# Expert stage in pairs of rows: each batch's gelu, weighing, diagonals and sums begin in its own step

### What is the reference?

```python
def one(xb):                                    # 128 tokens
    q = (xb @ wq).reshape(t, 8, 2, 128)
    s = jnp.einsum('thpd,pkd->thpk', q, sub)
    sv, si = lax.top_k(s, 16)
    cand = (sv[:, :, 0, :, None] + sv[:, :, 1, None, :]).reshape(t, 8, 256)
    cv, ci = lax.top_k(cand, 16)
    e = (jnp.take_along_axis(si[:, :, 0], ci // 16, axis=-1) * 128
         + jnp.take_along_axis(si[:, :, 1], ci % 16, axis=-1))
    g = jax.nn.softmax(cv, axis=-1)
    a = jax.nn.gelu(jnp.einsum('td,thkd->thk', xb, pu[e]), approximate=False)
    return jnp.einsum('thk,thkd->td', g * a, pv[e])
```

### What does the change do?

All four dots of batch n come first in VectorE's step n. Gelu and weighing are done in two pairs of slots: the first pair right behind the dots, the second between the two halves of the step's units (halves by the cost model, `two_parts`). ScalarE makes the first pair's diagonals at the head of the step and the second pair's between the halves. TensorE adds the first pair between the halves and the second pair at the head of the next step. GpSimd gathers u and v of the same batch one behind the other, where v was one batch behind. The list of rows on VectorE is no longer shifted by a step. In a step, units of the next group up to the last scores or turn go ahead of a choice's part (`in_order`).

```diff
@@ -308,6 +308,13 @@
         room += 0.1
 
 
+def two_parts(units):
+
+    cost = [max(0.01, sum(costs(u))) for u in units]
+    cut = min(range(len(units) + 1), key=lambda k: (abs(sum(cost[:k]) - sum(cost[k:])), k))
+    return units[:cut], units[cut:]
+
+
 def not_ahead_of(u):
 
 
@@ -352,6 +359,13 @@
 LAST_IN_PLACE = [max(p for p in range(PAIRS) if in_place(tiles[0], p)) for tiles in GROUP_TILES]
 
 
+def in_order(fixed, spread):
+
+    wait = next((n for n in reversed(range(len(spread))) if spread[n][0] in ("scores", "turn")), -1) + 1
+    cut = next((n for n, u in enumerate(fixed) if u[0] in ("first", "second", "best", "found", "experts")), len(fixed))
+    return fixed[:cut] + spread[:wait] + fixed[cut:] + spread[wait:]
+
+
 def build_steps():
 
 
@@ -375,11 +389,11 @@
         for n, us in keys.items():
             fixed[n - first] += us
         spread, split, room = spread_out(with_first_keys(g + 1) if g + 1 < NG else [], first, fixed)
-        steps += [(first + n, fixed[n] + spread[n]) for n in range(len(fixed))]
+        steps += [(first + n, in_order(fixed[n], spread[n])) for n in range(len(fixed))]
         rows += split
     steps.append((TOTAL, []))
 
-    return steps, [() if tile_of(n) == PTILES else VECTOR_SETS[rows[min(n + 1, TOTAL - 1)]] for n in range(TOTAL)]
+    return steps, [() if tile_of(n) == PTILES else VECTOR_SETS[rows[n]] for n in range(TOTAL)]
 
 
 STEPS, ON_VECTOR = build_steps()
@@ -1268,18 +1282,17 @@
                     last = mm(bank("keys", x, p)[0:R, k * NK:(k + 1) * NK], q[:, k, 0:R], subT[:, k % 2, :], start=True, stop=True)
                 last.then_inc(f_mm, 1)
 
-            def expert(n):
-                if n == 0:
-                    return
-                n -= 1
+            def add_rows(n, pair):
+
                 x, M = tile_of(n), width(tile_of(n))
+                rows = (2 * pair, 2 * pair + 1)
                 if x == PTILES:
 
                     first, final = batch_in_tile(n) == 0, n == TOTAL - 1
-                    if first:
+                    if first and pair == 0:
                         pe.wait_ge(sum_taken, x)
                     for half in range(2):
-                        for j in range(NB):
+                        for j in rows:
                             if half == 0:
                                 pe.wait_ge(v_in[n % 2][j], 16 * (n // 2 + 1))
                                 pe.wait_ge(diags, TENSOR_ROWS[NB * n + j + 1])
@@ -1287,7 +1300,7 @@
                                       v_ring[:, n % 2, j, half * 512:(half + 1) * 512], start=first, stop=final)
                             if half == 1:
                                 last.then_inc(v_mm, 1)
-                    if final:
+                    if final and pair == 1:
                         for half in range(2):
                             pe.wait_ge(folded[half], 1)
                             mm(ps[0:M, half, :], idents[:, :], fold[:, half * 512:(half + 1) * 512], start=True,
@@ -1295,6 +1308,8 @@
                     return
                 mine = [j for j in range(NB) if j not in on_vector(n)]
                 for j in mine:
+                    if j not in rows:
+                        continue
                     opens = batch_in_tile(n) == 0 and j == mine[0]
                     closes = NB * n + j == tile_end(x) - 1
                     if opens and x:
@@ -1313,11 +1328,17 @@
                       smp_mem_probs=smp_mem_probs, smp_mem_mix=smp_mem_mix, gate=gate, out=out, turn_h=turn_h,
                       query=query, head_keys=head_keys, keys=keys)
             for n, units in STEPS:
-                for u in units:
+                early, late = two_parts(units)
+                if n:
+                    add_rows(n - 1, 1)
+                for u in early:
                     if u[0] in DO:
                         DO[u[0]](*u[1:])
-                if n is not None:
-                    expert(n)
+                if n is not None and n < TOTAL:
+                    add_rows(n, 0)
+                for u in late:
+                    if u[0] in DO:
+                        DO[u[0]](*u[1:])
 
 
         @block.scalar
@@ -1522,18 +1543,22 @@
                 A.add(fn(raised[0:R, hs].rearrange("p h k -> p (h k)"), shifted[0:R, hs].rearrange("p h k -> p (h k)"), ACT.Exp),
                       raised_ready, choice(x, p, *h))
 
-            def make_diag(n):
-                if n:
-                    x, M = tile_of(n - 1), width(tile_of(n - 1))
-                    act.wait_ge(c4_ready, n)
-                    if n >= 3:
-                        act.wait_ge(v_mm, TENSOR_ROWS[NB * (n - 2)])
-                    for j in range(NB):
-                        if j not in on_vector(n - 1):
-                            A.add(fn(diag[:, (n - 1) % 2, j, 0:M], (ident if M == P else idents)[:, :], ACT.Copy,
-                                     scale=c4[:, (n - 1) % 2, j:j + 1]), diags, TENSOR_ROWS[NB * (n - 1) + j + 1])
-
-            def expert(n):
+            def make_diag(n, pair):
+                M = width(tile_of(n))
+                act.wait_ge(c4_ready, 2 * n + pair + 1)
+                if n >= 2:
+                    act.wait_ge(v_mm, TENSOR_ROWS[NB * (n - 2) + 2 * pair + 2])
+                for j in (2 * pair, 2 * pair + 1):
+                    if j not in on_vector(n):
+                        A.add(fn(diag[:, n % 2, j, 0:M], (ident if M == P else idents)[:, :], ACT.Copy,
+                                 scale=c4[:, n % 2, j:j + 1]), diags, TENSOR_ROWS[NB * n + j + 1])
+
+            def gelu(n, pair):
+                part = slice(2 * pair, 2 * pair + 2)
+                act.wait_ge(dots, NB * n + 2 * pair + 2)
+                A.add(fn(gelu4[:, n % 2, part], act4[:, n % 2, part], ACT.Gelu), gelus, 2 * n + pair + 1)
+
+            def close_tile(n):
                 x = PTILES if n == TOTAL else tile_of(n) - 1
                 if n == TOTAL:
                     A.add(fn(root_y[0:SAMPLE, x:x + 1], eps[0:SAMPLE, :], ACT.Sqrt))
@@ -1545,26 +1570,28 @@
                     A.add(fn(n_dump[0:R, :], h_buf[0:R, x % 2, :], ACT.Square, scale=D ** -0.5, accum_out=mean_y[0:R, x:x + 1]))
                     A.settle()
                     A.add(fn(root_y[0:R, x:x + 1], mean_y[0:R, x:x + 1], ACT.Sqrt, bias=eps[0:R, :]), y_squared, x + 1)
-                if n < TOTAL:
-                    act.wait_ge(dots, NB * (n + 1))
-                    A.add(fn(gelu4[:, n % 2, :], act4[:, n % 2, :], ACT.Gelu), gelus, n + 1)
 
             DO = dict(square=square, block=project, values=values, chunk=chunk, mem_k=mem_k, mem_v=mem_v, exps=exps,
                       probs=probs, mix=mix, keep_k=keep_k, knat=make_knat, smp_scores=smp_scores, smp_soft=smp_soft,
                       smp_probs=smp_probs, smp_mem=smp_mem, smp_mem_soft=smp_mem_soft, smp_mem_probs=smp_mem_probs,
                       gate=gate, square_h=square_h, turn_h=turn_h, query=query, head_keys=head_keys, keys=keys, found=found)
             for n, units in STEPS:
-
-                ahead = n is not None and n >= BATCHES * GROUP_TILES[-1][0]
+                early, late = two_parts(units)
+                deals = n is not None and n < TOTAL
+                if deals:
+                    gelu(n, 0)
+                    gelu(n, 1)
+                    make_diag(n, 0)
                 if n is not None:
-                    make_diag(n)
-                if ahead:
-                    expert(n)
-                for u in units:
+                    close_tile(n)
+                for u in early:
                     if u[0] in DO:
                         DO[u[0]](*u[1:])
-                if n is not None and not ahead:
-                    expert(n)
+                if deals:
+                    make_diag(n, 1)
+                for u in late:
+                    if u[0] in DO:
+                        DO[u[0]](*u[1:])
 
 
         @block.vector
@@ -1912,19 +1939,22 @@
                     V.add(v.scalar_tensor_tensor(u, u, 1.0, n2_cur[:, :], ALU.mult, ALU.mult, accum_out=act4[:, n % 2, j:j + 1]),
                           dots, NB * n + j + 1)
 
-            def weigh(n):
+            def weigh(n, pair):
                 x, b = tile_of(n), batch_in_tile(n)
                 weights = g_packed[:, :] if x == PTILES else g_all[:, x % 2, :]
-                dve.wait_ge(gelus, n + 1)
+                part = slice(2 * pair, 2 * pair + 2)
+                dve.wait_ge(gelus, 2 * n + pair + 1)
                 if n >= 2:
-                    dve.wait_ge(diags, TENSOR_ROWS[NB * (n - 1)])
-                V.settle()
-                V.add(v.tensor_tensor(c4[:, n % 2, :], gelu4[:, n % 2, :], weights[:, NB * b:NB * b + NB], ALU.mult), c4_ready, n + 1)
+                    dve.wait_ge(diags, TENSOR_ROWS[NB * (n - 2) + 2 * pair + 2])
+                V.settle()
+                V.add(v.tensor_tensor(c4[:, n % 2, part], gelu4[:, n % 2, part], weights[:, NB * b + 2 * pair:NB * b + 2 * pair + 2],
```

(45 more changed lines are left out.)

### What did one profiled run look like?

How to read it: one execution, slowest core, us unless ns; L and a number is a source line. 1 busy time by engine, 2 the same in 40 slices (tenths; PEclk the granted TensorE clock), 3 DMA queues, 4 the chain that set the end, 5 groups by cost and what they waited for, 6 DMA issues and landing times.

```text
span 3352.3 us, 31012 instructions
## 1 busy us (share of the span) xinstructions
PE 2825.0 (84%) x9130; PEld 1588.7 (47%) x9130; DVE 2493.9 (74%) x5837; ACT 711.2 (21%) x1825; POOL 2118.9 (63%) x2128
## 2 busy tenths in 40 slices
PE   8999998799899988889888888968887777777865
PEld 6876785555454534435544555533443233333320
DVE  2188876789888878778787877767877667777764
ACT  2132211222311112222222111111211212122211
POOL 0055655566776666666677666667667777767775
PEclk9999999899999998989987799989998889988888
DMA  8889999999999999999999999999999999999997
GB/s 304 319 349 372 375 410 384 406 383 407 365 410 410 411 405 392 404 392 410 408 392 409 409 411 410 409 405 397 405 404 398 410 409 409 407 393 409 398 405 313
DMA packets 374295, 1317.05 MB, mean 393 GB/s; under 512 B 37984, under 2 KB 42848, under 8 KB 374112
## 3 DMA queue, kind: packets, MB, share of 16 engines
q0 software_dynamic: 304608, 1108.41, 84.0%
q1 hardware_dynamic: 69520, 206.66, 16.0%
HBM read 1303.64 MB, written 12.26 MB: 393 GB/s over the span
## 4 chain that ended last, share of the span: by engine, by line
POOL 26%; PE 25%; DMA 22%; issue 14%; DVE 11%; ACT 2%; DVEq 0%; POOLq 0%; SPq 0%
DMA v_ring_sb<-peer_v,i_all_sb 17%; POOL u_ring_sb L2011 13%; POOL v_ring_sb L2023 13%; PE ps L1305 10%; DVE u_ring_sb L1912 5%; PE ps L1205 4%; PE ps L1246 3%; PE ps L1210 2%; DVE h_buf_sb L1926 2%; PE ps L970 2%; DMA u_ring_sb<-peer_u,i_all_sb 2%; PE ps L988 1%; PE ps L1220 1%; DMA v_ring_sb<-peer_v,i_packed_sb 1%; ACT area_sb L1388 1%
## 5 line engine op out<-in xcount | busy, mean ns | idle before, releaser
L1305 PE MATMUL ps<-v_ring_sb,diag_sb 128*128 128x512 f32 x2708 | 1405.6, 672 | 398.4 <-DMA v_ring_sb<-peer_v,i_all_sb 362.2
L2011 POOL DMA_INDIRECT u_ring_sb<-peer_u,i_all_sb x1024 | 1028.9, 1005 | 712.9 <-DVE u_ring_sb L1912 289.0
L1912 DVE SCALAR_TENSOR_TENSOR u_ring_sb<-u_ring_sb,ps 128x1024 f32<-128x1024 f32 x1056 | 1251.9, 1216 | 245.8 <-DMA u_ring_sb<-peer_u,i_all_sb 211.6
L2023 POOL DMA_INDIRECT v_ring_sb<-peer_v,i_all_sb x1024 | 1021.1, 997 | 456.3 <-issue 276.7
L1305 PEld LDWEIGHTS ps<-v_ring_sb,diag_sb 128*128 128x128 f32 x2708 | 565.7, 215 | 1145.5 <-issue 641.1
L1926 DVE SCALAR_TENSOR_TENSOR h_buf_sb<-v_ring_sb,c_sb,h_buf_sb 128x1024 f32<-128x1024 f32 x347 | 446.1, 1286 | 270.3 <-DMA v_ring_sb<-peer_v,i_all_sb 247.1
L1533 ACT ACTIVATE diag_sb<-ident_sb,c_sb 128x128 f32<-128x128 f32 x677 | 225.8, 392 | 1395.0 <-DVE c_sb L1922 1387.1
L1205 PE MATMUL ps<-xnT_sb,w_ring_sb 128*128 128x256 f32 (+3 forms) x1280 | 329.8, 411 | 1.6 <-DVE feats_sb L1702 1.6
L1205 PEld LDWEIGHTS ps<-xnT_sb,w_ring_sb 128*128 128x128 f32 x1280 | 235.0, 192 | 99.9 <-issue 29.1
L1246 PE MATMUL ps<-xnT_sb,w_ring_sb 128*128 128x256 f32 (+3 forms) x896 | 220.7, 405 | 4.4 <-DMA w_ring_sb<-w_q 4.4
L1246 PEld LDWEIGHTS ps<-xnT_sb,w_ring_sb 128*128 128x128 f32 x896 | 161.5, 192 | 66.0 <-issue 10.1
(11 more groups left out here) (272 smaller groups left out, 2107.7 us busy)
## 6 DMA issues: line engine op xcount, KB each, us to landing
w_ring_sb<-w_d SPq DMA_DIRECT2D x40, 1536.0 KB, 10.7
w_ring_sb<-w_q SPq DMA_DIRECT2D x14, 2048.0 KB, 20.0
w_ring_sb<-w_b SPq DMA_DIRECT2D x11, 2048.0 KB, 15.0
u_ring_sb<-peer_u,i_all_sb POOLq DMA_INDIRECT x1024, 14.0
v_ring_sb<-peer_v,i_all_sb POOLq DMA_INDIRECT x1024, 14.1
w_ring_sb<-w_out SPq DMA_DIRECT2D x6, 2048.0 KB, 21.7
feats_sb<-x SPq DMA_DIRECT2D x12, 512.0 KB, 13.5
u_ring_sb<-w_d SPq DMA_DIRECT2D x4, 1536.0 KB, 11.1
```

Source lines behind the costliest of these rows:

```text
L1305: last = mm(ps[0:M, half, :], diag[:, n % 2, j, 0:M], v_ring[:, n % 2, j, half * 512:(half + 1) * 512], start=opens, stop=closes)
L1912: V.add(v.scalar_tensor_tensor(u, u, 1.0, n2_cur[:, :], ALU.mult, ALU.mult, accum_out=act4[:, n % 2, j:j + 1]), dots, NB * n + j + 1)
L2011: g.indirect_dma_start(u_ring[:, n % 2, j, :], None, t["peer_u"], index(n, j)).then_inc(u_in[n % 2][j], 16)
L2023: g.indirect_dma_start(v_ring[:, n % 2, j, :], None, t["peer_v"], index(n, j)).then_inc(v_in[n % 2][j], 16)
```

### How fast was the old version?

| what | value |
| --- | --- |
| time, median of 3 | 3354.24 us (3353.62 to 3355.0) |
| profiled execution, its time and its span | 3354.11 us, 3352.3 us |
| TensorE busy | 2825.0 us (84%) |
| VectorE busy | 2493.9 us (74%) |
| ScalarE busy | 711.2 us (21%) |
| GpSimd busy | 2118.9 us (63%) |
| bytes moved, mean rate | 1317.05 MB, 393 GB/s |
| share of the software queue (the gathers) | 84.0% of 16 engines' span |

### Faster or slower?

Change in run time: +7.9%.

The changed kernel takes 3620.15 us (median of 4, 3618.42 to 3623.14) against 3354.26 us: ratio 1.0795, 95% interval 1.0782 to 1.0808. It is slower by 266 us, with nearly the same bytes (1317.11 MB against 1317.05) and the same sums.

What follows compares the result with a forecast made beforehand. The transfer queue was taken to bound the kernel first, with TensorE and VectorE close behind. Of 28 us (11.9, 5.9, 3.2, 6.9) below 405 GB/s it counted on 11: 3354 - 11 = 3343 us, range 3312 to 3369.

Steps and rivals of the forecast that it cites:

- the price of one wait: TensorE and ScalarE meeting the wait for gelu, weighing and diagonals in mid-step; no loss for it in the 3343 us.
- the strongest way to the other side: TensorE's mid-step wait losing 0.3 us in some 60 steps before 1,000 us: about 3372 us; slower overall had chance 0.29.
- The place: Four stretches before 1,000 us below 405 GB/s, 28 us together; last 23 us and first 200 us left as is.
- less than a step of slack: Gelu, weighing and diagonals between a batch's own dots and sums; 0.3 us a step if TensorE lost there.
- The expected gain: Shorter gather waits (290.3 us on dots, 178.4 on sums) and v-row waits (247.1 us), giving 11 us.
- the gathers' waits under a full queue: GpSimd's waits on dots and sums: mostly no loss, since the DMA is full while they last.
- two fifths of the unsaturated stretches: About 11 of 28 us gained below 405 GB/s, where TensorE and VectorE are nearly full with work that stays.

Runs made afterwards that it cites:

- the first experiment: Changed kernel with the first pair's sums moved behind all dense units of the step, on TensorE alone; 3405.26 us, ratio 1.0147.

### Why was the prediction wrong?

**It forecast 3343 us, 11 us faster; it came out at 3620 us, far outside the range that ended at 3369.** The step that failed is the price of one wait: gelu, weighing and diagonals now lie between a batch's own dots and its own sums, and TensorE meets that wait in mid-step. The forecast itself counted it as nothing. Only the strongest way to the other side had it, at 0.3 us in each of some 60 steps before 1,000 us, 3372 us in all. It measured 3.1 us in each of 73 steps (867.3 to 1095.7 us together, 228 of 270 us of growth), ten times as much. These are the steps with a single dense unit, gates, scores and output projections above all.

**The place was wrong too.** The prediction looked for loss and gain only where the DMA ran under 405 GB/s, before 1,000 us, and put nothing down for the time behind that, where the queue was full. But 191 of the 228 us lie between 1,000 and 2,600 us. The queue that was full there did not stay full: from 2,000 to 2,500 us it moved 346 GB/s in place of 405. Once the engines waited for one another, the gathers waited for them.

**The main cause.** A step's units are cut in two halves by estimated cost, and a lone gate unit of 8 us (5.32 and 2.74) can't be cut: it falls into the late half. TensorE then goes from the last sums of one batch straight to the first sums of the next. Their diagonal needs that batch's four dots (4.58 us), weighing and a diagonal (0.17 and 0.41 us), and VectorE starts the dots only behind its own use of that gate. So gate, dots and sums run one after the other: the 33 gate steps among the 73 went from 12.4 to 16.7 us on average, the longest to 19.8. In the kernel before, the sums were a batch behind and lay behind the gate, so the gate covered the wait (TensorE stood 28.4 us for diagonals in all, against 550.3 after). Three single moves show it: with the first pair's sums moved behind the late half on TensorE alone the kernel took 3405.3 us, so that 215 of the 266 us were back; with a lone unit put into the early half, and all other steps as changed, 3411.6 us; with both rows taken from the first pair wherever VectorE sums two of a batch's four, so that TensorE had none there, 3449.5 us, and 151 of the 171 us that this gave back lie in the 40 lone-unit steps of that kind (621.6 to 470.5 us).

**The cost of slack was not worked out from rows that were there.** In the trace of the kernel before, four dots of 1.2 us, the weighing and the diagonal make over 5 us, and a gate unit is one piece of 8 us. Laying these in the order of the three engines' programs gives the circle (gate, dots, diagonal, sums, next gate) without any run. The prediction spoke of "less than a step of slack" and took a small number; in these steps nothing was left on TensorE to fill it.

**The clock took part.** TensorE's granted clock in the stretch from 2,000 to 2,500 us went from 0.91 to 0.83, and its busy time in the whole run grew by 72.6 us for 8 matmuls fewer. In a gate step read closely, the four matmuls after 4.38 us of idling took 3.75 us against 1.88, with a granted clock of 0.50, that is, the lower of the two levels, 1.2 in place of 2.4 GHz; the higher one came back within the next sixteen. With the sums moved to the end of the step busy time was 2812.8 us, against 2825.0 before and 2897.6 with the change. The Trainium skill, "TensorE: Matmul & The Clock Gate", section "What's actually happening", states these two levels and that the lower one follows idling; the durations here agree.

**The expected gain did not come.** The prediction counted on 11 of 28 us from stretches where the DMA moved under 405 GB/s, since u and v buffers would come free earlier. The v buffers did come free earlier: worked out from the traces, a v buffer was free again on average 11.4 us after the first dot of its batch, where it had been 21.5 us. VectorE's waits for v rows went (247.1 to 5.2 us), and so did GpSimd's on the dots (290.3 to 26.1). GpSimd's wait for the sums grew all the same (178.4 to 678.4 us), but GpSimd also comes to v sooner now: it gathers v on average 10.5 us ahead of its batch's first dot, where it was 2.8 us behind it. None of this turned into time. And where the DMA is full, behind 2,600 us, a step takes 10.2 us before and after. With the sums at the end of the step the buffers came free just as early (11.4 us), and the kernel still stood 51 us above the one before. That the gathers' waits under a full queue are no loss fits the runs; the second wrong step was to count two fifths of the unsaturated stretches as gain, with nothing to show that the gathers, and not the compute engines, set their pace.

**The gathers' new order was not at fault.** With v put one batch behind u again, and all else changed, the kernel took 3681.6 us. Nor was ScalarE's queue the main cause, but it is a second one: with the sums at the end of the step, and the exponentials (and the first step's evictions) ahead of the gelu, 3405.3 us fell to 3376.9, and 24 of these 28 us came from the seven steps with exponentials (109.0 to 85.0 us). What makes up the last 24 us stays open; the list of VectorE's rows and the new order of units were not tried alone.

### What carries over to other kernels?

When work of a batch is moved a step earlier across several in-order engines, write down for each step what the consuming engine still has to do between the producer's start and its own use; where the plan's unit can't be cut, that cover may be zero, and the step's length becomes the sum of the engines' times in place of the largest of them. Place the consumer behind the largest indivisible piece; here the buffers came free no later for it (11.4 us after the first dot either way). And read a wait's price from steps that differ in little but that wait: here fourteen steps without a row in the first pair, which lost nothing, pointed to the cause before the first experiment.

### What was not expected of the hardware?

That a wait on TensorE can cost more than its own length. After 4.38 us idle the twenty matmuls behind it took 3.2 us more (3.75 and 6.60 us, against 1.88 and 5.32), until the granted clock was back: 1.7 times the wait. That is not a fixed price. The wait of the gate step before it, 5.80 us, was followed by 3.35 us for four matmuls and 5.32 for sixteen, 1.5 us more, or 1.25 times the wait. Over the whole run 191.8 us of further idling came with 72.6 us of further busy time, 1.4 times.
